# Input RMSNorm of the next block computed inside the current block, in a hybrid GLA and convolution decoder layer

## What was changed

- Two RSTD tiles, one for even and one for odd blocks. New generators `a1_stats` (loads half tiles of x, Square, matmul with ones, rstd) and `a1_norm` (loads x again, writes U), each with two buffers at the end of BIG.
- For block 0 both run ahead of the loop. In a pre block `a1_stats` of the next block is a third lane, and `a1_norm` follows the lanes. In block 2 `a1_stats` of block 3 is a third lane of b1, and `a1_norm` a third lane of b2.
- The ple norm writes Y instead of U, and b2 projects from Y.
- In b1 and b2, `stats_mm` of an output tile is called after the next projection of its lane instead of before it.
- WALOW is padded with zeros from 16 to 128 columns. b2 keeps its product in G0 (no T0). Lane B of the pre blocks has two PSUM banks, not three; scratch of the pre convolution is smaller.

```diff
+            XS = [vf(18432, 1024), vf(19456, 1024)]
+            XSH = [vf(18432, 512), vf(18944, 512)]
+            SQN = [vb(19456, 512), vb(19712, 512)]
+            PTF = PT[:, :].bitcast(F32)
...
+            def a1_stats(blk, bank, bkey):
+                t0 = blk * TB
+                R = RS[blk % 2]
+                i = 0
+                for hf in range(2):
+                    for kc in range(KC):
+                        xs, k_xs = XSH[i % 2]
+                        sq, k_sq = SQN[i % 2]
+                        i += 1
+                        S.dma('sp', lambda e: e.dma_start(
+                            out=xs[:, :], in_=xT[xrows(kc), t0 + hf * 512:t0 + (hf + 1) * 512]),
+                            [], k_xs, 'xs%d' % (i % 2))
+                        act(sq[:, :], xs[:, :], AF.Square, k_xs, k_sq)
+                        S.op('pe', lambda e: e.matmul(bank, ONESB[:, :], sq[:, :],
+                                                      start=(kc == 0), stop=(kc == KC - 1)),
+                             k_sq + ['ONESB'], [bkey], sig=True)
+                        if kc % 2 == 1:
+                            yield
+                    rstd_from(R[:, hf * 512:(hf + 1) * 512], [('rstd', blk % 2, hf)], bank, [bkey], 1.0 / D)
+                    yield
+
+            def a1_norm(blk):
+                t0 = blk * TB
+                R = RS[blk % 2]
+                for kc in range(KC):
+                    xs, k_xs = XS[kc % 2]
+                    S.dma('sp', lambda e: e.dma_start(out=xs[:, :], in_=xT[xrows(kc), t0:t0 + TB]),
+                          [], k_xs, 'xn%d' % (kc % 2))
+                    S.op('dve', lambda e: e.scalar_tensor_tensor(
+                        out=U[:, kc, :], in0=xs[:, :], scalar=ppc(PP_NM + kc), in1=R[:, :],
+                        op0=ALU.mult, op1=ALU.mult),
+                        k_xs + [('rstd', blk % 2, 0), ('rstd', blk % 2, 1), 'PP'], [('U', kc)])
+                    if kc % 2 == 1:
+                        yield
+
+            run_lanes([a1_stats(0, PS[6][:, :], ('ps', 6))])
+            run_lanes([a1_norm(0)])
...
-                    run_lanes([chain(*tasksA), chain(*tasksB)])
+                    run_lanes([chain(*tasksA), chain(*tasksB), a1_stats(blk + 1, PS[6][:, :], ('ps', 6))])
+                    run_lanes([a1_norm(blk + 1)])
                     continue
...
                 def b1(ocs, banks):
+                    pend = None
                     for oc in ocs:
                         slot = next_w(('wo', oc))
                         proj(slot, banks, y_rhs, y_keys)
+                        if pend is not None:
+                            stats_mm(pend)
                         yield
...
-                        order1.append(oc)
-                        stats_mm(oc, len(order1) == 1, len(order1) == KC)
+                        pend = oc
+                    yield
+                    stats_mm(pend)
...
+                lanesB = [b1(range(0, KC, 2), (0, 1)), b1(range(1, KC, 2), (2, 3))]
+                nxt = blk + 1 < NBLK
+                if nxt:
+                    lanesB.append(a1_stats(blk + 1, PTF, 'pt'))
+                run_lanes(lanesB)
...
-                        proj(slot, banks, u_rhs, u_keys)
+                        proj(slot, banks, y_rhs, y_keys)
                         for hf in range(2):
                             sl = slice(hf * 512, (hf + 1) * 512)
                             sigmoid_chain(G0[:, sl], k_g0, PS[banks[hf]][:, :], [('ps', banks[hf]), 'PN'],
                                           scale=-1.0, bias=pnc(PN_BPG + oc))
+                        if pend is not None:
+                            stats_mm(pend)
                         yield
...
+                        pend = oc
                         yield
-                        order2.append(oc)
-                        stats_mm(oc, len(order2) == 1, len(order2) == KC)
...
+                    stats_mm(pend)
...
+                lanesB = [b2(range(0, KC, 2), (0, 1), 16384, 4), b2(range(1, KC, 2), (2, 3), 17408, 4)]
+                if nxt:
+                    lanesB.append(a1_norm(blk + 1))
+                run_lanes(lanesB)
```

More of the change, by code:

```diff
@@ L194, in build_nc @@
     wg = nc.dram_tensor("wg", [NG, 128, KC * 128], F32, kind="ExternalInput").ap()
-    walow = nc.dram_tensor("walow", [128, KC * 16], F32, kind="ExternalInput").ap()
+    walow = nc.dram_tensor("walow", [128, KC * 128], F32, kind="ExternalInput").ap()
     wple = nc.dram_tensor("wple", [128, 2 * D], F32, kind="ExternalInput").ap()
@@ L211, in build_nc @@
         WPLE = sb("WPLE", [128, 2, D], BF16)
-        WALOW = sb("WALOW", [128, KC, 16], BF16)
+        WALOW = sb("WALOW", [128, KC, 128], BF16)
         WALPHA = sb("WALPHA", [16, 512], F32)
@@ L219, in build_nc @@
         ONESF = sb("ONESF", [128, 128], F32)
-        RSTD = sb("RSTD", [128, TB], F32)
+        RS = [sb("RSTD0", [128, TB], F32), sb("RSTD1", [128, TB], F32)]
         SQ = sb("SQ", [128, 2, TB], BF16)
@@ L343, in emit @@
                                             mul=-1.0), ['PP'], ['PN'])
-            ALOW = RSTD
-            k_alow = ['alow', ('rstd', 0), ('rstd', 1)]
+            cur = {}
             def gla(h, o, bl, main, lane):
@@ L395, in gla @@
                         PS[bz[hf]][:, :], WALPHA[0:16, h * 128:(h + 1) * 128],
-                        ALOW[0:16, hf * 512:(hf + 1) * 512], start=True, stop=True),
-                        ['WALPHA'] + k_alow, [('ps', bz[hf])])
+                        cur['ALOW'][0:16, hf * 512:(hf + 1) * 512], start=True, stop=True),
+                        ['WALPHA'] + cur['k_alow'], [('ps', bz[hf])])
                 for hf in range(2):
@@ L559, in conv @@
                 B_ = Banks(bl)
-                SIG, k_sig = vf(o + 0, 1024)
-                Cb, k_c = vb(o + 1024, 1536)
                 hk = ['halo%d' % g]
                 if not main:
+                    SIG, k_sig = vf(o + 0, 256)
+                    Cb, k_c = vb(o + 256, 512)
                     slot = next_w(('cg', g))
@@ L578, in conv @@
                     return
+                SIG, k_sig = vf(o + 0, 1024)
+                Cb, k_c = vb(o + 1024, 1536)
                 SGB, k_sgb = vb(o + 1792, 1024)
@@ L659, in conv, with xrows @@
                         k_a0 + k_sgb, [('Y', 8 + g)])
+            XS = [vf(18432, 1024), vf(19456, 1024)]
+            XSH = [vf(18432, 512), vf(18944, 512)]
+            SQN = [vb(19456, 512), vb(19712, 512)]
+            PTF = PT[:, :].bitcast(F32)
+            def xrows(kc):
+                return slice(kc * 128, (kc + 1) * 128)
+            def a1_stats(blk, bank, bkey):
[33 more added lines that the diff above has]
+            run_lanes([a1_norm(0)])
             for blk in range(NBLK):
@@ L663, in emit @@
                 t0 = blk * TB
-                Xv = BIG[:, 0:KC * TB].rearrange("p (a b) -> p a b", a=KC)
+                RSTD = RS[blk % 2]
+                rk = [('rstd', blk % 2, 0), ('rstd', blk % 2, 1)]
+                ALOW = RSTD
+                k_alow = ['alow'] + rk
+                cur['ALOW'] = ALOW
+                cur['k_alow'] = k_alow
+                Hv = BIG[:, 0:KC * TB].rearrange("p (a b) -> p a b", a=KC)
                 def xkeys(kc):
                     return bk(kc * TB, (kc + 1) * TB)
[L669 to L690, removed]
+                proj(None, (0, 1), u_rhs, u_keys, wap=lambda kc: WALOW[:, kc, :])
                 for hf in range(2):
@@ L700, in emit @@
                     tasksA = [gla(0, 0, [0, 1, 2, 3], False, 0), gla(2, 0, [0, 1, 2, 3], False, 0)]
-                    tasksB = [gla(1, 7936, [4, 5, 6], False, 1), gla(3, 7936, [4, 5, 6], False, 1)]
+                    tasksB = [gla(1, 7936, [4, 5], False, 1), gla(3, 7936, [4, 5], False, 1)]
                     if blk == NPRE - 1:
@@ L704, in emit @@
                             (tasksA if g % 2 == 0 else tasksB).append(
-                                conv(g, 15872 if g % 2 == 0 else 17664,
-                                     [0, 1, 2, 3] if g % 2 == 0 else [4, 5, 6], False))
-                    run_lanes([chain(*tasksA), chain(*tasksB)])
+                                conv(g, 15872 if g % 2 == 0 else 16384,
+                                     [0, 1, 2, 3] if g % 2 == 0 else [4, 5], False))
+                    run_lanes([chain(*tasksA), chain(*tasksB), a1_stats(blk + 1, PS[6][:, :], ('ps', 6))])
+                    run_lanes([a1_norm(blk + 1)])
                     continue
                 tm = (blk - NPRE) * TB
-                Hv = Xv
                 for kc2 in range(2):
@@ L719, in emit, with stats_mm @@
                           [], xkeys(oc), 'x%d' % oc)
-                def stats_mm(oc, first, last):
+                cnts = {'n': 0}
+                def stats_mm(oc):
+                    cnts['n'] += 1
+                    first = cnts['n'] == 1
+                    last = cnts['n'] == KC
                     sq = SQ[:, oc % 2, :]
@@ L728, in stats_mm @@
```

(49 more changed lines are left out.)

## The program it belongs to

```python
u = rmsnorm(h, norm_mix)                 # the norm that the change moves
proj = u @ w_in                          # 2048 -> 6160
q, k, v, a_low, g_a, c_val, c_gate, g_b = split(proj)
log_a = log_sigmoid(a_low @ w_alpha + b_alpha) / 16       # a_low: 16 columns
o = gla_chunked(q, k, v, log_a)          # 4 heads, state carried along the sequence
y_a = rmsnorm(o, gla_norm) * silu(g_a)
c = causal_depthwise_conv(c_val * sigmoid(c_gate), width 31) + conv_b
y_b = silu(group_layernorm(c)) * silu(g_b)
h = h + concat([y_a, y_b]) @ w_out
gate = sigmoid(rmsnorm(h, ple_norm) @ w_ple_gate + b_ple_gate)
h = h + gate * (p_i @ w_ple)
return rmsnorm(h, final_norm)
```

## The kernel as it stood

| | before |
|---|---|
| time, median of 2 runs | 2576.41 us |
| profiled execution, its own time | 2588.88 us |
| its span (slowest core, 2) | 2587.8 us |
| TensorE (PE) busy | 1991.9 us, 77% |
| ScalarE (ACT) busy | 815.5 us, 32% |
| VectorE (DVE) busy | 769.2 us, 30% |
| chain that ended last | PE 63%, ACT 13%, DVE 11%, issue 6%, DMA 5% |
| granted TensorE clock, mean of the cores | 0.853 to 0.868 of full speed |

### One profiled run, no edit

How to read it: one execution, slowest core, us unless ns; L and a number is a source line. 1 busy time by engine, 2 the same in 40 slices (tenths; PEclk the granted TensorE clock), 3 DMA queues, 4 the chain that set the end, 5 groups by cost and what they waited for, 6 DMA issues and landing times.

```text
span 2587.8 us, 24373 instructions; the slowest of 8 cores (2557.4 to 2587.8 us)
## 1 busy us (share of the span) xinstructions
PE 1991.9 (77%) x8481; PEld 844.5 (33%) x8640; DVE 769.2 (30%) x1141; ACT 815.5 (32%) x1211; POOL 109.1 (4%) x210
## 2 busy tenths in 40 slices
PE   2875975597998978789776627969999696987663
PEld 0332333243444433334222201424444343432221
DVE  0431431222434233221411134134342232141123
ACT  3113111324435334311223313334453333113332
POOL 0000000000000000000000000000000000000000
PEclk9976777699999989878788856989999897988886
DMA  8234236722131321363211272312223124622204
GB/s 201 33 65 130 33 65 125 136 49 48 26 65 33 57 41 33 65 155 62 44 33 33 41 191 85 59 31 49 50 41 57 25 49 106 138 50 41 34 8 130
DMA packets 48537, 176.06 MB, mean 68 GB/s; under 512 B 5392, under 2 KB 5776, under 8 KB 48288
## 3 DMA queue, kind: packets, MB, share of 16 engines
q0 software_dynamic: 29664, 107.03, 24.9%
q1 hardware_dynamic: 18752, 67.46, 8.7%
HBM read 264.71 MB, written 16.78 MB: 109 GB/s over the span
## 4 chain that ended last, share of the span: by engine, by line
PE 63%; ACT 13%; DVE 11%; issue 6%; DMA 5%; SPq 1%; ACTq 0%; DVEq 0%; another core or an unknown queue 0%; POOL 0%; POOLq 0%
PE ps L295 49%; ACT BIG L279 10%; PE ps L627 7%; DMA BIG<-xT 3%; DVE U L685 2%; DMA W<-wg 2%; PE ps L394 2%; PE ps L725 2%; ACT SQ L279 1%; DVE U L750 1%; DVE BIG L789 1%; SPq L670 1%; DVE BIG L502 1%; PE ps L495 1%; ACT RSTD L279 1%
## 5 line engine op out<-in xcount | busy, mean ns | idle before, releaser
L295 PE MATMUL ps<-U,W 128*128 128x512 bf16 (+1 forms) x5017 | 1176.4, 395 | 61.2 <-DMA W<-wg 28.3
L295 PEld LDWEIGHTS ps<-U,W 128*128 128x128 bf16 x5120 | 516.6, 104 | 712.3 <-issue 211.1
L279 ACT ACTIVATE BIG<-BIG 128x512 f32<-128x512 f32 (+3 forms) x560 | 371.5, 666 | 186.5 <-DVE BIG L404 70.1
L279 ACT ACTIVATE BIG<-ps 128x512 f32<-128x512 f32 (+2 forms) x248 | 144.0, 584 | 579.5 <-PE ps L295 480.3
L295 PE MATMUL ps<-Y,W 128*128 128x512 bf16 x1002 | 249.9, 409 | 9.9 <-DVE BIG L550 8.4
L279 ACT ACTIVATE SQ<-BIG 128x1024 bf16<-128x1024 f32 x128 | 132.7, 1050 | 356.8 <-DVE BIG L739 237.1
L627 PE MATMUL ps<-BIG 128*128 128x512 bf16 x972 | 227.1, 390 | 2.7 <-ACT BIG L279 1.5
L257 POOL DMA_DIRECT2D W<-wg x200 | 105.6, 529 | 2346.6 <-PE ps L295 1181.4
L279 ACT ACTIVATE BIG<-ps,PN 128x512 f32<-128x512 f32 x96 | 65.8, 686 | 388.7 <-PE ps L295 320.8
L295 PEld LDWEIGHTS ps<-Y,W 128*128 128x128 bf16 x1024 | 106.1, 104 | 149.7 <-issue 87.7
L774 DVE TENSOR_TENSOR BIG<-BIG,ps 128x512 f32<-128x512 f32 x64 | 44.0, 688 | 359.5 <-PE ps L770 344.5
(11 more groups left out here) (69 smaller groups left out, 866.2 us busy)
## 6 DMA issues: line engine op xcount, KB each, us to landing
W<-wg POOLq DMA_DIRECT2D x200, 512.0 KB, 5.3
BIG<-xT SPq DMA_DIRECT2D x96, 512.0 KB, 17.7
outT<-BIG SPq DMA_DIRECT2D x32, 512.0 KB, 9.4
WPLE<-wple POOLq DMA_DIRECT2D x1, 1024.0 KB, 15.1
PBLK<-pT POOLq DMA_DIRECT2D x4, 256.0 KB, 7.5
PP<-pp SPq DMA_DIRECT2D x1, 171.0 KB, 2.4
CST<-cst SPq DMA_DIRECT2D x1, 128.0 KB, 2.6
WALOW<-walow POOLq DMA_DIRECT2D x1, 64.0 KB, 7.6
```

The costliest lines, as they stand in the source:

```text
L279: S.op('act', lambda e: e.activation(out=out, in_=in_, func=func, **kw), reads, writes)
L295: S.op('pe', lambda e: e.matmul(PS[banks[hf]][0:M, 0:N], lhsT, rhs_of(kc, hf), start=(kc == 0), stop=(kc == KC - 1)), wk + rkeys_of(kc), [ ...
```

## Expected

Bounds: x's load, statistics and normalization at block borders; TensorE waiting for ScalarE in b2. Terms 83 - 58 + 50 + 20 + 14 + 30 + 7 + 15 = +161 us; predicted 2730 us, range 2665 to 2795.

## Measured

Change in run time: +8.8%.

The changed kernel takes 2810.14 us (median of 11 runs, 2792.01 to 3061.69), the kernel before 2588.34 us (10 runs) beside it: 1.0884 times the kernel before, 95% interval 1.0825 to 1.0943. In some executions the cores of one die show a lower granted clock and the program takes longer; the ratio leaves those out, so it is not quite the quotient of the two medians. The changed kernel is slower by about 9%; 2730 us had been forecast, with 2795 as the upper bound.

A forecast was written before the change was run, and what follows sets the result against it.

The forecast's parts named there:

- b2, +83 us forecast: Second half of main blocks: both projections of a pair wait 5.3 us, PLE series of 5.2 us on top; +83 us.
- the other side: In b2, deferred statistics free TensorE of waits, only the 5.2 us series remains: -118 in place of +83, 2536 us.
- Start, +50 us forecast: Before block 0's first decay matmul nothing hides the input stage: 137 us against 86, +50 us.
- The two-tile loading: Input path: 5.3 us per 512 KB load, 1.3 us normalization, two buffers; 3.3 us a tile, 53 us per block.
- Blocks 0 and 1, +34 us forecast: Exposed normalization before blocks 1 and 2, +20 us, and extra statistics matmuls there, +14 us.
- the extra statistics matmuls there: Statistics matmuls added to the blocks ahead of blocks 1 and 2: +14 us.
- The normalization term: Exposed normalization before blocks 1 and 2: +20 us beyond what loading there costs in the kernel before.
- b1 with the third lane, +52 us forecast: b1 of the third block: statistics lane running alone +30, its matmuls +7, loads queued behind sixteen others +15 us.
- lonely end: b1 of the third block: about 17 statistics steps against 9 rounds of projections, the rest runs alone, +30 us.
- The other 22 us of the forecast: b1 of the third block: the statistics lane's matmuls +7 us, its loads queued behind sixteen others +15 us.
- Border of the main blocks, -58 us forecast: Between main blocks: with U ready, the next block's first decay matmul comes near 1539 instead of 1597, -58 us.

## Review

### Why the prediction was right about the direction and too low

The changed kernel took 1.0884 times the kernel before; slower had been forecast, but 2730 us where 2810 was measured. Of these 80 us, 62 are missing in the sum of the forecast's terms. The sum itself gives 2737 us and was put down as 2730, and the 2576 us that it starts from were measured again as 2588.

**The main cause.** The change emits statistics matmuls straight behind a Square that is itself the last piece of ScalarE's work in that round. Engines work off their instructions in program order, so TensorE stands until ScalarE has finished the round. In b2 it is the sigmoid chain that stands ahead of the Square: 5.38 us of waiting after each of the two projections of a pair, a pair takes 37.1 us instead of 30.6, and b2 grew from 252.1 and 250.4 us to 294.6 and 297.3. In blocks 0 and 1 it is the decay work of two heads: 12.7 to 13.2 us ahead of the first projection of each pair of heads. With b2's statistics put back to their old place alone, the ratio fell to 1.0551; with b2's Squares put ahead of the sigmoid chain, to 1.0117; with the statistics matmuls of blocks 0 and 1 one step later alone, to 1.0592.

By the Trainium skill, page "PSUM — Partial Sum Buffer", section "Engine vs sequencer instructions", the queues of ScalarE and VectorE are strictly first in, first out, and matmuls start in program order. The traces agree: moving one Square from behind six sigmoid operations to ahead of them took the 5.38 us wait away.

**b2, +83 us forecast.** Right: +89.4 measured, by the forecast's mechanism (both projections followed by a wait, the PLE series on top), and 250.9 and 252.6 us with the old order alone. The forecast named the other side too: had deferral freed TensorE of the waits, b2 would have gained 118 us in both blocks together. With the Squares put ahead of the sigmoid chain it gained 110 (195.4 and 197.5 us). The 12.6 us of waits per pair in that price stand in no row, though: 5.4 us of PLE steps and 5.32 of waiting are 10.7.

**Start, +50 us forecast.** Right in the sum: +54.5 measured (+59.7 on core 4); with block 0's old input stage alone the ratio fell by 0.0208, about 53 us. In its parts it was luck: the statistics were to end at 79 us and the rest to take 58; the first normalization came at 95.0 and the rest took 45.6. The two-tile loading was priced at 5.3 us a load for 512 KB, which is the time of a weight load on another queue; the loads of x took 4.6 us, and 3.0 us for 256 KB. By the Trainium skill, page "DMA: Bandwidth & Descriptors", section "Anatomy of one DMA — SWDGE (gpsimd) path", a load issued by GpSimd takes about 2.0 us plus its bytes over 436 GB/s. Worked out for 256 and 512 KB that is an estimate of 2.6 and 3.2 us. The traces have more: 3.0 and 4.6 us for x, which SyncE issues, and 5.4 us for the 512 KB weight loads, which GpSimd issues.

**Blocks 0 and 1, +34 us forecast: the step that failed.** The forecast counted "the extra statistics matmuls there" as +14 us, the time of 64 matmuls, and added 20 us for a normalization that nothing hides. Measured: +46.4 and +49.2. The statistics lane was priced by its work and not by where its matmuls stand in TensorE's order. The forecast applied exactly this reading to b2 and not to the other place where the change emits Square and matmul back to back. In place of a cost of 64 short matmuls the runs showed four waits of 12.7 to 13.2 us, with shorter ones beside them. One step later, the same matmuls on the same data cost about 75 us less, and the two blocks then took 26 us more than before the change, within the 34 forecast. The normalization term was wrong the other way: from the last state matmul of block 0 to the first decay matmul of block 1 it took 48 us before (loads, statistics, normalization) and takes 46 now (loads and normalization, two tiles in flight). The input stage got hardly shorter by moving its statistics away. What remains went from sixteen loads in flight to two, and VectorE's normalizations stood 179.5 us behind those loads in the whole kernel. That two in flight are the reason is shown by a run for the start alone; here it is read from these waits.

**b1 with the third lane, +52 us forecast.** Right, though the slowest cores show +32.9: there the kernel before ran part of this stretch at a granted clock of 0.83, 23.9 us slower than core 4 at 0.93 with the same matmuls. On cores 4 to 7 the stretch grew by 51.7 to 59.6 us. The lane's lonely end is there as forecast (+30): the last residual add of b1 ends at 1405.1 us, the ple norm begins at 1440.2, and TensorE is busy for 10.6 us between them; before the change these 35.1 us were 4.6. These two rows of the changed kernel stand in it:

```profile
1415.73 1.26 ACT L279 ACTIVATE BIG<-BIG 128x512 bf16<-128x512 f32 x2 [2.30 <-DMA BIG<-xT]
1419.26 0.63 ACT L279 ACTIVATE BIG<-BIG 128x512 bf16<-128x512 f32 x1 [2.27 <-DMA BIG<-xT]
```

These Squares wait for their loads. The other 22 us of the forecast (matmuls and late loads) came to 27 on core 4, where the stretch grew by 59.6 us and its lonely end by 32.3. No run took this term apart.

**Border of the main blocks, -58 us forecast.** Right in its mechanism, and a little low: the final norm of block 2 started 87.3 us ahead of the first decay matmul of block 3 before, now 7.0. By the next ple norm 48.5 us are left of that on the slowest cores, 67.7 to 75.0 on cores 4 to 7; core 1, which the 48.5 come from, ran the stretch at a granted clock of 0.89, core 4 at 0.93. After the first projections TensorE waits for ScalarE, and that for the stores of the final norm to free the scratch:

```profile
1734.83 19.22 DVE L838 SCALAR_TENSOR_TENSOR BIG<-BIG,PP,RSTD 128x1024 f32<-128x1024 f32 x16 [4.71 <-ACT RSTD L279]
...
1765.34 0.60 ACT L279 ACTIVATE BIG<-ps 128x512 f32<-128x512 f32 x1 [5.00 <-DMA outT<-BIG]
...
1766.08 4.28 PE L295 MATMUL ps<-U,W 128*128 128x512 bf16 x13 [8.16 <-ACT BIG L279]
```

So the prefetch gained about 70 us, and only once in the program: there is one border between main blocks. The costs came in every block. What the waits for the stores cost is read from these rows alone; no run tested it.

With b2's order, the matmuls of blocks 0 and 1 and block 0's input stage set right together, the kernel took 1.0056 times the kernel before, as the single savings had added up to (1.0051). So the account closes, and even then the prefetch only about pays for itself. That kernel has b2's old order. No run put b2's Squares ahead of the sigmoid chain together with the other two parts. If those savings add as well, it would take an estimated 0.962 times the kernel before (1.0884 less 0.0767, 0.0292 and 0.0208), and the gain would come from b2 and not from the prefetch.

### What to carry to other kernels

Before you price an instruction that is moved into another lane, ask what stands ahead of its producer on the producer's engine, and put the consumer a step later or the producer a step earlier: here the place of b2's Squares on ScalarE alone was worth 197 us, with the same work done. Price a lane by the waits that it puts into the engine that sets the time, at every place where the change emits it and not only at the first that you find. A prefetch with two buffers in place of sixteen loads in flight can take as long as the whole stage that it was to shorten.

### What the runs showed of the hardware that was not expected

- Waiting costs twice. In b2 the granted clock was 0.82 and 0.83 before, 0.74 and 0.73 with the longer waits. With the waits gone, the 32 matmuls of a projection took 7.07 us, and 8.15 behind the PLE series. Behind a wait of 5.38 us or behind the PLE series of the changed kernel they took 8.49 to 9.48 us, where they run partly at the lower of the two levels (1.2 instead of 2.4 GHz).
- Padding WALOW from 16 to 128 columns shows no cost: mean of a matmul 561 ns before and 562 ns after.
- One core's stretch can mislead. The same 896 matmuls of one stretch took 245.0 us on core 2 and 221.1 us on core 4 of one execution, at granted clocks of 0.83 and 0.93. Compare other cores, with their clocks beside them, before you call a term of a forecast wrong.
